# Bias products of five tiles moved into the projection's steps, and four weight chunks held until the first gather, in a mixture-of-experts kernel

### What does this kernel compute?

```python
h = h + merged @ w_out[layer]                     # 1024 tokens x 1024
hf = rms_norm(h, ffn_norm_g[layer])
logits = hf @ router_w + router_b                 # 32 experts
top_vals, top_idx = lax.top_k(logits, 4)
gates = jax.nn.softmax(top_vals, axis=-1)
...
up = xb @ w_up[e] + b_up[e]                       # xb: the rows routed to expert e
act = clamped_swiglu(up[:, :D_FF], up[:, D_FF:])
y = act @ w_down[e] + b_down[e]
h = h + segment_sum(y * gate, token)
```

### What does the change do?

The bias products of tiles 0 to 4 are issued at the head of steps 4 to 8, into banks 4 and 5, which the transposes of the step use next (these wait for the additions). VectorE adds them in steps 3 to 7, one after the additions of the projection, one after the first instruction of the normalisation. ScalarE's queue stores these five tiles at the ends of steps 4 to 8. Tiles 5 to 7 are done after the steps, as all eight were. SyncE waits for the first gather already ahead of up chunk 4 and not only ahead of the down chunks; the later passes find that semaphore already there.

```diff
--- before.py
+++ after.py
@@ -793,6 +793,7 @@
                 for c in range(NCHUNK):
                     if c == UP_CH:
                         sp.wait_ge(h2_stored, 16 * NTOK)
+                    if c == RING:
                         sp.wait_ge(gathered, 32)
                     sp.wait_ge(pe_done, p * PER_PASS + chunk_free(c))
                     dst = up_chunk(c) if c < UP_CH else down_chunk(c - UP_CH)
@@ -916,6 +917,10 @@
             pool.sem_inc(experts_done, 1)
 
         def experts_act(act):
+            def store_rows(t):
+                act.wait_ge(h2_added, 2 * t + 2)
+                act.dma_start(h_dram[t * P:(t + 1) * P, :], h_rows[:, t, :]).then_inc(h2_stored, 16)
+
             for s in range(NTOK + 1):
                 if s >= 1:
                     t = s - 1
@@ -938,6 +943,8 @@
                     act.wait_ge(exp_in, t + 1)
                     act.activation(expo[:, t, :], top_v[:, t, 0:4], ACT.Exp, bias=ntop[:, t:t + 1],
                                    accum_out=esum[:, t:t + 1]).then_inc(exp_out, 1)
+                if s >= 4:
+                    store_rows(s - 4)
 
             def hi(p, d):
                 landed(act, p, UP_CH + d)
@@ -981,9 +988,8 @@
             act.dma_start(over_dram, over_vi).then_inc(over_out, 16)
             act.wait_ge(over_out, 16)
             act.dma_start(over_row, over_dram.rearrange("(o q) f -> o (q f)", o=1)).then_inc(over_in, 16)
-            for t in range(NTOK):
-                act.wait_ge(h2_added, 2 * t + 2)
-                act.dma_start(h_dram[t * P:(t + 1) * P, :], h_rows[:, t, :]).then_inc(h2_stored, 16)
+            for t in range(NTOK - 3, NTOK):
+                store_rows(t)
             act.wait_ge(over_in, 16)
             act.sem_inc(y_done, 1)
             act.wait_ge(h_ready, 2 * NTOK)
@@ -1023,6 +1029,12 @@
             dve.sem_inc(a_done, 4)
             dve.wait_ge(mix_ready, 96)
             dve.wait_ge(merged, 16)
+
+            def add_bias(t, c, b):
+                dve.wait_ge(bias_ready, 2 * t + c + 1)
+                hh = h_rows[:, t, c * 512:(c + 1) * 512]
+                dve.tensor_tensor(hh, hh, bank[b + c][:, :], ALU.add).then_inc(h2_added, 1)
+
             for s in range(NTOK + 2):
                 if s < NTOK:
 
@@ -1032,9 +1044,13 @@
                         dve.wait_ge(h_ready, 2 * t + c + 1)
                         hh = h_rows[:, t, c * 512:(c + 1) * 512]
                         dve.tensor_tensor(hh, hh, bank[2 * (t % 2) + c][:, :], ALU.add).then_inc(h_added, 1)
+                    if s >= 3:
+                        add_bias(s - 3, 0, 4)
                     ht = slice(t, t + 1)
                     dve.wait_ge(sq_done, t + 1)
                     dve.tensor_scalar(h_v[:, ht], h_ss[:, ht], 1.0 / D, EPS, ALU.mult, ALU.add).then_inc(v_done, 1)
+                    if s >= 3:
+                        add_bias(s - 3, 1, 4)
                     dve.wait_ge(rt_done, t + 1)
                     link(dve.reciprocal(h_r[:, ht], h_r[:, ht]))
                     newton(dve, link, h_r[:, ht], h_v[:, ht], h_t[:, ht])
@@ -1090,11 +1106,9 @@
             link(dve.tensor_copy(over_v[:, 2:3], cum[:, NF - 1:NF]))
             link(dve.tensor_copy(over_v[0:E_N, 3:4], bank[6][0:E_N, E_N:E_N + 1]))
             dve.tensor_copy(over_vi, over_v).then_inc(over_done, 1)
-            for t in range(NTOK):
+            for t in range(NTOK - 3, NTOK):
                 for c in range(2):
-                    dve.wait_ge(bias_ready, 2 * t + c + 1)
-                    hh = h_rows[:, t, c * 512:(c + 1) * 512]
-                    dve.tensor_tensor(hh, hh, bank[2 * (t % 2) + c][:, :], ALU.add).then_inc(h2_added, 1)
+                    add_bias(t, c, 2 * (t % 2))
             dve.wait_ge(bup_turned, 1)
             dve.tensor_copy(bias_T, bank[4][:, :]).then_inc(bup_done, 1)
             dve.wait_ge(bup_done, 1)
@@ -1223,7 +1237,15 @@
                     if c % 2:
                         ins.then_inc(h_ready, 1)
 
+            def biased(t, b):
+                pe.wait_ge(place_done, t + 1)
+                for c in range(2):
+                    pe.matmul(bank[b + c][:, :], gmat_T[:, t, :], bdown[:, c * 512:(c + 1) * 512], start=True, stop=True).then_inc(bias_ready, 1)
+
             for s in range(NTOK + 2):
+                if 4 <= s <= NTOK:
+                    pe.wait_ge(hf_T_done, 2 * (s - 1))
+                    biased(s - 4, 4)
                 if s < NTOK:
                     projected(s, (0, 1))
                 if 1 <= s <= NTOK:
@@ -1231,6 +1253,8 @@
                     pe.wait_ge(hf_done, t + 1)
                     if t >= 1:
                         pe.wait_ge(hf_T_done, 2 * t)
+                    if s >= 4:
+                        pe.wait_ge(h2_added, 2 * (s - 4) + 2)
                     for c in range(2):
                         for a in range(4):
                             ins = pe.transpose(bank[4 + c][:, a * P:(a + 1) * P], hf_rows[t % 2][:, (4 * c + a) * P:(4 * c + a + 1) * P], ident)
@@ -1261,12 +1285,10 @@
                 ins = pe.transpose(bank[4][:, a * P:(a + 1) * P], raw_bias[:, a, :], ident)
             ins.then_inc(bup_turned, 1)
             pe.wait_ge(h_added, 2 * NTOK)
-            for t in range(NTOK):
-                pe.wait_ge(place_done, t + 1)
-                if t >= 2:
+            for t in range(NTOK - 3, NTOK):
+                if t == NTOK - 1:
                     pe.wait_ge(h2_added, 2 * (t - 2) + 2)
-                for c in range(2):
-                    pe.matmul(bank[2 * (t % 2) + c][:, :], gmat_T[:, t, :], bdown[:, c * 512:(c + 1) * 512], start=True, stop=True).then_inc(bias_ready, 1)
+                biased(t, 2 * (t % 2))
             pe.wait_ge(bup_done, 1)
             pe.wait_ge(h2_added, 2 * NTOK)
             pe.wait_ge(over_in, 16)
```

### What did one profiled run look like?

The page is one execution under the profiler, slowest core; times in us unless marked ns, Lnnn a source line. Parts: engine busy times, 40 slices in busy tenths (PEclk is TensorE's granted clock), DMA queues, the critical chain, the costliest instruction groups (busy, mean ns, idle before and its releaser), DMA issues.

```text
span 2876.8 us, 43871 instructions
## 1 busy us (share of the span) xinstructions
PE 2693.4 (94%) x16083; PEld 2314.4 (80%) x16084; DVE 1355.5 (47%) x2698; ACT 879.1 (31%) x1345; POOL 468.0 (16%) x519
## 2 busy tenths in 40 slices
PE   6998869999999999989999999999998999998994
PEld 4665547777778887959999999999998999997993
DVE  3133313333356663444665466564645565664444
ACT  2101022322345551312342333332323233432223
POOL 1455410000000000231111111211111111111100
PEclk9999979989989999969999999999999999999997
DMA  5301110000001113067898898997887889987853
GB/s 149 89 23 30 30 37 1 15 15 2 12 30 45 44 59 118 30 250 246 281 346 285 267 336 306 312 339 233 289 273 248 306 301 309 353 300 237 266 175 126
DMA packets 246057, 511.48 MB, mean 178 GB/s; under 512 B 31505, under 2 KB 63761, under 8 KB 245970
## 3 DMA queue, kind: packets, MB, share of 16 engines
q1 hardware_dynamic: 203664, 445.23, 43.7%
q0 software_dynamic: 22400, 51.29, 7.2%
q10 hardware_dynamic: 19906, 13.72, 1.8%
HBM read 475.92 MB, written 42.63 MB: 180 GB/s over the span
## 4 chain that ended last, share of the span: by engine, by line
PE 92%; DVE 3%; issue 2%; ACT 1%; DMA 1%; ACTq 1%; SPq 0%; DVEq 0%; POOL 0%; POOLq 0%
PE bank L1306 35%; PE bank L1940 5%; PE bank L1336 4%; PE bank L1337 4%; PE bank L1338 4%; PE bank L1221 4%; PE bank L1845 4%; PE bank L1988 3%; PE bank L1990 3%; PE bank L1989 3%; PE bank L1929 3%; PE bank L1809 3%; PE bank L1863 2%; PE bank L1962 2%; PE bank L1328 2%
## 5 line engine op out<-in xcount | busy, mean ns | idle before, releaser
L1306 PEld LDWEIGHTS bank<-arena,ring 128*128 128x128 f32 x4096 | 514.3, 192 | 14.3 <-issue 12.0
L1306 PE MATMUL bank<-arena,ring 128*128 128x128 f32 (+2 forms) x4096 | 516.1, 288 | 10.3 <-issue 10.3
L1306 PE MATMUL bank<-arena 128*128 128x128 f32 (+2 forms) x4096 | 512.8, 287 | 0.0
L1306 PEld LDWEIGHTS bank<-arena 128*128 128x128 f32 x4096 | 509.7, 191 | 0.0
L1118 DVE TENSOR_SCALAR arena<-bank,arena 128x192 f32<-128x192 f32 x512 | 189.4, 411 | 360.5 <-PE bank L1306 359.5
L1104 DVE TENSOR_TENSOR lo_arena<-arena,w_hi 128x2048 fp32r<-128x2048 f32 x128 | 292.0, 2281 | 0.0
L945 ACT ACTIVATE w_hi<-arena 128x2048 fp32r<-128x2048 f32 x128 | 242.6, 1895 | 0.0
L1336 PE MATMUL bank<-w_hi,act_hl 128*128 128x512 f32 x512 | 205.4, 401 | 22.2 <-issue 22.2
L1337 PE MATMUL bank<-w_hi,act_hl 128*128 128x512 f32 x512 | 202.3, 395 | 0.0
L1338 PE MATMUL bank<-lo_arena,act_hl 128*128 128x512 f32 x512 | 200.9, 392 | 0.0
L955 ACT ACTIVATE act_hl<-arena 128x384 fp32r<-128x384 f32 x128 | 67.0, 524 | 417.1 <-DVE arena L1133 417.1
(11 more groups left out here) (338 smaller groups left out, 4076.0 us busy)
## 6 DMA issues: line engine op xcount, KB each, us to landing
ring<-in_w_up_dram SPq DMA_DIRECT2D x128, 1024.0 KB, 7.3
arena<-in_w_up_dram SPq DMA_DIRECT2D x128, 1024.0 KB, 6.7
arena<-in_w_down_dram SPq DMA_DIRECT2D x128, 1024.0 KB, 5.9
ring<-in_w_in_dram SPq DMA_DIRECT2D x15, 1024.0 KB, 5.5
arena<-in_x_dram SPq DMA_DIRECT2D x16, 512.0 KB, 8.9
ring<-in_w_ssm_glu_dram SPq DMA_DIRECT2D x8, 512.0 KB, 4.4
ring<-in_w_attn_o_dram SPq DMA_DIRECT2D x4, 1024.0 KB, 5.2
ring<-in_w_out_dram SPq DMA_DIRECT2D x4, 1024.0 KB, 5.2
```

What stands on the lines that cost most here:

```text
L1306: ins = pe.matmul(bank[u % 4][:, a * PASS:a * PASS + rows], up_chunk(2 * m + k // 4)[:, k % 4, f:f + P], x_T[:, k, 0:rows], start=(k == 0) ...
```

### What were the times without the change?

| what | value |
|---|---|
| time, median of 3 runs | 2884.51 us (2849.25 to 2884.7) |
| profiled execution, its own time | 2878.74 us |
| span of the profile | 2876.8 us |
| mean granted TensorE clock | 0.957 of full speed |
| TensorE matmul busy | 2693.4 us (94%) |
| VectorE busy | 1355.5 us (47%) |
| ScalarE busy | 879.1 us (31%) |
| GpSimd busy | 468.0 us (16%) |
| chain that ended last | TensorE 92%, VectorE 3%, issue 2% |

### Did it help?

Slower: a run takes 0.62% more time than it did.

| | before | after |
|---|---|---|
| median | 2865.28 us (20 runs, 2849.25 to 2884.7) | 2883.7 us (20 runs, 2873.8 to 2919.04) |
| ratio after / before | | 1.0062, 95% interval 1.0038 to 1.0086 |
| span of the profiled execution | 2876.8 us | 2890.1 us |
| mean granted TensorE clock | 0.957 | 0.955 |

The changed kernel is slower by 18.4 us at the medians, 0.6%. Medians here are taken over all runs, while the ratios leave out the few that lay over 1.5% above the fastest of the same kernel.

What follows compares the result with a forecast made beforehand. TensorE bounds the steps, the gather the tail. Tail 17.3 us less, steps 7.1 and additions 1.3 more: TensorE alone about 9 us earlier, but the gather makes it about 1 us later; net 0, 2881 us, 2848 to 2893.

Steps and rivals of the forecast that it cites:

- The price of a pair in the steps: Steps, ahead of the last projected tile: four of the five pairs at 1.77 us add 7.1 us, with no idle time.
- the strongest rival: Steps: clock falls; pair and half projection doubled cost 8.8 us, in four steps 35 us, 2919 us; no own chance given.
- The tail's other terms: Tail: ten products leave, 17.3 us less; waiting VectorE additions add 1.3 us to the chain after the last projection.
- The gather as the new limit: Tail: the gather, estimated at 1283.8, becomes the last wait, and x is turned about 1 us later than before.
- The hold of four weight chunks until the first gather: Ahead of the turning: holding up chunks 4 to 7, with fewer row stores, brings the gather 3 us sooner.
- the forecast of no change: Whole kernel: net 0, give or take 5 us; within 2% at 0.95.

### Why was the prediction wrong?

"The steps" are the stretch from the first projection to the end of the last, "the tail" is what follows up to TensorE's first transpose of the rows gathered for the first expert ("the turning"), and "the second turning" is the same for the second expert, inside the first expert pass. A "pair" is the two bias products of one tile.

**Main cause.** The time rose by 18.4 us at the medians, ratio 1.0062. Of that 10.5 us lie between the first projection and the second turning, in the same place in both traces of the changed kernel (10.5 and 10.7 us). The steps became 15.1 us longer and the tail only 5.4 us shorter, because the first gather, not the bias products, ended its wait. Of the 15.1 us, 8.3 come from what the pairs multiply, operands that fill only 32 rows: with pairs of the same size over 128 rows in the same place, the steps took 139.6 us and not 147.9, and the time of the kernel did not separate from that of before (0.9998, interval 0.9968 to 1.0028). The other 6.8 us are the four pairs themselves, 1.72 us each even then. What is left of the medians' difference, 8 us, no trace locates.

**The price of a pair in the steps: the step that failed, mis-sized.** The prediction took 1.77 us for a pair, worked out from products on 128 rows, and 7.1 us for the four ahead of the last projection. At the full clock a pair on 32 rows took 1.91 us, on 128 rows 1.72 us. More than that, the clock fell to its lower level within two of the four pairs, so that the steps grew by 15.1 us, twice the term.

**The clock: the strongest rival was half right.** The prediction named it as the way to be slower, since products on 32 rows had not raised the clock in the tail, and priced it as one pair and one half of a projection at the lower level in each of four steps, 35 us in all. It happened at two pairs of four, steps 5 and 7 in each trace with the pairs in this place, and no half ran slow to its end: 9.97 and 9.49 us, where 6.91 doubled would be 13.8. The loss by the clock was 7.1 us (5.6 in the halves, 1.4 in the pairs). So the rival should have stood in the sum, at a part of its size, and not beside it. The Trainium skill, page "TensorE: Matmul & The Clock Gate", section "Part 1: The HAM clock gate", says that "the default state is throttled, and activity releases the throttle", and gives the two levels as 1.2 and 2.4 GHz. The traces agree on the two levels (0.50 and 1.00 in the rows). But TensorE was busy without a gap when the clock fell: in these traces a busy engine, with products on 32 rows, did not hold it. With 128 rows it held. Those products read other values too, most of the 32 gates being zero, so whether the rows or the values count stays open, and so does why it was steps 5 and 7.

**The tail's other terms: right.** Ten products fewer were put at 17.3 us less; the tail's products took 10.60 us and not 27.67, 17.1 less. Behind the last projection 1.3 us were allowed for the additions on VectorE; the last table entry was issued 27.7 us after it, against 26.3 before.

**The gather as the new limit: right.** The prediction let the gather become the last wait. TensorE waited 11.59 us, ended by the gather, where before the wait was 1.38 us and ended by VectorE, behind the last bias addition. The tail could give back only its slack over the gather: with the pairs left out altogether the turning came 40.9 us after the last projection against 47.7 before. The turning was forecast about 1 us later than before and came 9.7 us later (190.2 against 180.5 us from the first projection); 8.0 us of the gap are the steps' (15.1 against 7.1).

**The hold of four weight chunks until the first gather: right in sign and size.** Three microseconds were allowed for it and for the earlier stores. With the hold taken away alone, the turning came 3.4 us later. The four chunks then load in the stretch in which the last entries, the indices and the gathered rows have to pass.

**The passes: left out.** The prediction had no term for them, since no line of theirs changes. But TensorE stalls in some of them, before the change as after it, and such a pass takes 11 to 20 us more, for nothing that the profile names. This is such a stall in the chain of the changed kernel, from the third pass:

```profile
1447.03 2.21 DVE lo_arena L1118
1449.24 4.82 issue
```

The operands were ready at 1449.24 us, and the product started at 1454.06. The idle time that such stalls put ahead of the down products (total us, times, longest) was nearly the same, first in the kernel before, then in the changed one:

```profile
PE bank L1336 <- issue: 22.2, 2, 11.1
```
```profile
PE bank L1358 <- issue: 22.4, 2, 11.3
```

The stall came with packets of the instruction queue (5 of them between 1440 and 1460 us, none between 1490 and 1510). The number of those packets goes with the stalls: 47 and 48 in two traces without one, 64 to 66 in four with two, 71 with three, and 318 in the kernel with the pairs left out, which took 3525.58 us. Ten thin products ahead of the loop of passes, whose result nothing reads, took that kernel to 2840.66 us with 47 packets. This points to instructions that reach TensorE late, though no row names the engine that the packets are for; and what stands ahead of the loop can decide how often it happens. The Trainium skill, page "Runtime: NRT & Kernel Launch", section "Instruction fetch mechanics", says that a taken branch to a target outside the part of the stream that is held has to load it before the engine goes on; the passes' loop branches by the number of rows, and these traces fit that. Which property of the stream (its length, or where the loop begins in it) makes the difference stays open.

For the changed kernel itself the share of the stalls is not isolated: 18.4 less 10.5 leaves 8 us, and passes without a stall are as long as before. For more stalls speaks that all 32 of its runs took 2870 us or more, while the kernel before went down to 2849 us in two of its three series. Against it speaks that the profiled runs hold two stalls on either side, 31.9 us together before and 37.5 after, and that with the hold alone taken away, which leaves TensorE's instructions as they were, the profiled run had none and 48 packets, where the two of the changed kernel had 66 and 71. So the number varies from run to run of nearly the same program, and the 8 us may be partly chance.

**The spread, and luck.** The range given, 2848 to 2893 us, held the median, and a difference within 2% was forecast rightly. That the 2881 us forecast lie so near the measured 2883.7 is luck: the forecast started from the median of the three runs of before that were known, 2884.51 us, where 20 runs have 2865.28 us, and this start was too high by about as much as the kernel became slower. What failed is the forecast of no change: the interval of the measured ratio, 1.0038 to 1.0086, lies wholly above 1, and 10.5 us of the change stand in the traces.

### What carries over to other kernels?

Before work is moved out of a slow tail into a fast stage, look at the rows of the array that it fills: a pair of products on 32 rows cost no less than one on 128 (1.91 against 1.72 us), and its neighbours may pay for it by the clock (here 7.1 of the 8.3 us that four pairs cost more). Ask next what else the tail waits for; its slack over that, here 5 to 7 us where the products took 27.7 us, is all that can be gained. And in a kernel that loops over code with branches, look at the instruction queue's packets and at "issue" in the waits before a difference of one per cent is put down to the edit.

### What did the runs show of the hardware that was not expected?

- With TensorE busy all the time, the granted clock fell from 1.00 to 0.50 at two of four pairs of products on 32 rows; pairs of the same columns on 128 rows, with other values, left it at 1.00 at all four.
- Ten products (twenty TensorE records) fewer ahead of the loop of passes brought 318 instruction packets and 3525.58 us; ten thin products added in the tail for them brought 47 packets and 2840.66 us.
- A 2 KB store to DRAM took 7.7 us beside the loading of weight chunks (5.4 us in the kernel before), and 1.4 us with the chunks held.
